# Attention stretch of a hybrid encoder layer: the rounding of q and of the w_out tiles moves from ScalarE to GpSimd, and the split of the next q moves to the first head of a pass

### What is the reference?

```python
def layer(x, c, conv_buf, h0, k_past, v_past, ik_past, ...):
    hn = rms_norm(x, g_norm) * (1.0 + scale) + shift
    u = hn @ w_in                       # 1024 x 5192
    xa, za, q, k, v, zb, iq, ik, iw = jnp.split(u, IN_OFFSETS, axis=-1)
    h, h_last = rg_lru(causal_conv(xa, ...), ...)
    ya = rms_norm(h, g_a) * silu(za)
    # per block of 128 queries: indexer scores, top-k keys, attention over these keys
    score = sum_h iw[t, h] * relu(iq[t, h] . ik[s])
    idx = top_k(score, topk)            # 256 (prompt), 144 (sample)
    ob = softmax(q . k[idx] * HEAD_DIM ** -0.5) @ v[idx]
    yb = rms_norm(ob, g_b) * silu(zb)
    y = concat([ya, yb]) @ w_out        # 2048 x 1024
    x_out = x + gate * y
# then rms_norm(x_out, g_final)
```

### What was edited?

GpSimd does both parts of the split of q (from the second pass on) and of the eight w_out tiles: it waits for the load, copies into the rounded tile, and then subtracts. ScalarE's two rounding instructions behind the last exponential of a pass go away, with their waits for the loads; its rounding of the first q stays. GpSimd's split of q of the next pass stands at the first head of a pass instead of the last, but for the first pass.

```diff
@@ GpSimd, split_q(p_)
+                if p_ >= 1:
+                    pool.wait_ge(q_in[g], 16 * (p_ // 2 + 1))
+                    if p_ >= 2:
+                        pool.wait_ge(qk_ready, GROUP * (p_ - 1))
+                    pool.tensor_copy(q_hi[:, heads, 0:rows_], q_raw[:, :, 0:rows_]).then_inc(q_hi_done, 1)
                 pool.wait_ge(q_hi_done, p_ + 1)
                 pool.tensor_tensor(q_lo[:, heads, 0:rows_], q_raw[:, :, 0:rows_], f32(q_hi[:, heads, 0:rows_]),
                                    ALU.subtract).then_inc(q_lo_done, 1)
@@ GpSimd, in the order of the attention
             for kind, n in attention_order():
                 if kind == "head":
                     p_ = n // GROUP
-                    if n % GROUP == GROUP - 1 and p_ + 1 < len(PASSES):
+                    if n % GROUP == (0 if n >= GROUP else GROUP - 1) and p_ + 1 < len(PASSES):
                         split_q(p_ + 1)
                     k = p_ - WO_PASS
                     if n % GROUP == GROUP - 1 and 0 <= k < KT:
+                        pool.wait_ge(wo_in[k % 2], 16 * (k // 2 + 1))
+                        pool.tensor_copy(woa_hi[:, k, :], wo_raw[:, k % 2, :]).then_inc(wo_hi_done, 1)
                         pool.wait_ge(wo_hi_done, k + 1)
                         pool.tensor_tensor(woa_lo[:, k, :], wo_raw[:, k % 2, :], f32(woa_hi[:, k, :]),
                                            ALU.subtract).then_inc(wo_lo_done, 1)
@@ ScalarE
-            def split_q(p_):
...
-                act.wait_ge(q_in[g], 16 * (p_ // 2 + 1))
-                if p_ >= 2:
-                    act.wait_ge(qk_ready, GROUP * (p_ - 1))
-                nc.scalar.activation(q_hi[:, heads, 0:rows_], q_raw[:, :, 0:rows_], ACT.Copy).then_inc(q_hi_done, 1)
@@ ScalarE, exponentials(n), behind the exponential
-                p_ = n // GROUP
-                if n % GROUP == GROUP - 1 and p_ + 1 < len(PASSES):
-                    split_q(p_ + 1)
-                k = p_ - WO_PASS
-                if n % GROUP == GROUP - 1 and 0 <= k < KT:
-                    act.wait_ge(wo_in[k % 2], 16 * (k // 2 + 1))
-                    nc.scalar.activation(woa_hi[:, k, :], wo_raw[:, k % 2, :], ACT.Copy).then_inc(wo_hi_done, 1)
@@ ScalarE, before the attention
                 if m == 6:
-                    split_q(0)
+                    i, g = PASSES[0]
+                    rows_ = tile_at(i)[1]
+                    act.wait_ge(q_in[g], 16)
+                    nc.scalar.activation(q_hi[:, GROUP * g:GROUP * (g + 1), 0:rows_], q_raw[:, :, 0:rows_],
+                                         ACT.Copy).then_inc(q_hi_done, 1)
```

More of the change, by code:

```diff
@@ L1301, in _ @@
             lru_step(7, True)
-            def split_q(p_):
-                i, g = PASSES[p_]
-                rows_ = tile_at(i)[1]
-                heads = slice(GROUP * g, GROUP * (g + 1))
-                act.wait_ge(q_in[g], 16 * (p_ // 2 + 1))
-                if p_ >= 2:
-                    act.wait_ge(qk_ready, GROUP * (p_ - 1))
-                nc.scalar.activation(q_hi[:, heads, 0:rows_], q_raw[:, :, 0:rows_], ACT.Copy).then_inc(q_hi_done, 1)
             def probs_of(u):
```

### What does the profiler show before the change?

One profiled execution on the slowest core, in us unless ns is written; L12 is line 12 of the kernel. 1 busy time (PEld: TensorE's weight loads), 2 busy tenths in 40 slices (PEclk: granted clock), 3 DMA queues, 4 the chain that ended last, 5 costly groups with the idle time before them and its releaser, 6 DMA issues.

```text
span 1089.5 us, 15866 instructions
## 1 busy us (share of the span) xinstructions
PE 1004.8 (92%) x5658; PEld 901.9 (83%) x5658; DVE 755.4 (69%) x1687; ACT 511.1 (47%) x857; POOL 386.3 (35%) x247
## 2 busy tenths in 40 slices
PE   5989999999999999999999956988898789999995
PEld 3678999999989999999999955677776578888773
DVE  1677888999972669999989993666666426543345
ACT  4435666112224777777763116667776425111110
POOL 0223567211112455555566722343322323222120
PEclk9989999999999999999999988999999989999998
DMA  9612001322351222222235303244323327332221
GB/s 300 207 43 70 20 2 60 101 80 81 101 142 47 78 66 67 68 75 83 83 99 181 99 28 110 69 111 105 92 76 97 78 58 241 94 100 87 78 68 58
DMA packets 128283, 100.79 MB, mean 93 GB/s; under 512 B 12176, under 2 KB 119200, under 8 KB 128224
## 3 DMA queue, kind: packets, MB, share of 16 engines
q1 hardware_dynamic: 128224, 100.04, 31.1%
HBM read 74.04 MB, written 25.99 MB: 92 GB/s over the span
## 4 chain that ended last, share of the span: by engine, by line
PE 74%; DVE 11%; ACT 5%; issue 4%; DMA 2%; SPq 1%; POOL 1%; DVEq 0%; ACTq 0%
PE ps L589 22%; PE ps L590 21%; PE ps L591 21%; PE ps L1774 2%; DMA q_raw<-q_scratch 2%; PE ps L1504 2%; PE ps L1598 2%; DVE tie_rank L2133 2%; PE ps L1599 1%; PE ps L1489 1%; DVE bias L2064 1%; PE ps L1667 1%; DVE bias L2138 1%; DVE pt_lo L2273 1%; DVE tie_eq L2136 1%
## 5 line engine op out<-in xcount | busy, mean ns | idle before, releaser
L589 PE MATMUL ps<-h_hi,w_hi 128*128 128x364 f32 (+1 forms) x984 | 325.5, 331 | 4.8 <-DVE h_lo L1960 4.1
L590 PE MATMUL ps<-h_lo,w_hi 128*128 128x364 f32 (+1 forms) x984 | 324.4, 330 | 0.0
L591 PE MATMUL ps<-h_hi,w_lo 128*128 128x364 f32 (+1 forms) x984 | 324.1, 329 | 0.0
L2064 DVE TENSOR_SCALAR_CACHE_REDUCE bias<-scores,thr,pick 128x1024 bf16<-128x1024 f32 (+6 forms) x217 | 210.0, 968 | 0.0
L908 POOL TENSOR_TENSOR w_lo<-w_raw,w_hi 128x1024 fp32r<-128x1024 f32 (+1 forms) x41 | 100.1, 2443 | 297.5 <-ACT w_hi L1102 227.5
L589 PEld LDWEIGHTS ps<-h_hi,w_hi 128*128 128x128 f32 (+1 forms) x984 | 184.6, 188 | 7.1 <-issue 4.2
L590 PEld LDWEIGHTS ps<-h_lo,w_hi 128*128 128x128 f32 (+1 forms) x984 | 184.8, 188 | 2.0
L591 PEld LDWEIGHTS ps<-h_hi,w_lo 128*128 128x128 f32 (+1 forms) x984 | 184.6, 188 | 0.7
L1021 POOL TENSOR_TENSOR y_lo<-y_raw,y_hi 128x1024 fp32r<-128x1024 f32 (+1 forms) x18 | 41.7, 2319 | 125.6 <-ACT y_hi L1383 125.6
L1117 ACT ACTIVATE stage<-ps 128x364 f32<-128x364 f32 (+1 forms) x54 | 24.4, 473 | 113.6 <-PE ps L591 113.5
L1102 ACT ACTIVATE w_hi<-w_raw 128x1024 fp32r<-128x1024 f32 (+1 forms) x41 | 43.2, 1054 | 54.7 <-PE ps L591 52.5
(11 more groups left out here) (261 smaller groups left out, 2088.6 us busy)
## 6 DMA issues: line engine op xcount, KB each, us to landing
w_raw<-in_w_in SPq DMA_DIRECT2D x40, 512.0 KB, 4.6
w_mod_raw<-in_w_mod SPq DMA_DIRECT2D x8, 1024.0 KB, 12.6
y_raw<-y_scratch SPq DMA_DIRECT2D x16, 512.0 KB, 4.4
wo_raw<-in_w_out SPq DMA_DIRECT2D x10, 512.0 KB, 4.9
q_scratch<-stage SPq DMA_DIRECT2D x8, 546.0 KB, 3.6
y_scratch<-y_a SPq DMA_DIRECT2D x8, 546.0 KB, 3.6
zb_scratch<-stage SPq DMA_DIRECT2D x8, 546.0 KB, 3.8
x_in<-in_x_prompt SPq DMA_DIRECT2D x8, 512.0 KB, 8.1
```

The lines of the kernel that those rows point to most:

```text
L589: nc.tensor.matmul(out, w_part_hi, x_hi, start=first, stop=False)
L590: nc.tensor.matmul(out, w_part_hi, x_lo, start=False, stop=False)
L591: return nc.tensor.matmul(out, w_part_lo, x_hi, start=False, stop=last)
L2064: counted[i] = choose(V.tensor_scalar(bias[0:r, bias_at(i):bias_at(i) + n], tile_scores(i), limit, start, op, ALU.add, accum_out=cell(coun ...
```

### How long did it take before?

| | |
|---|---|
| median of 3 runs | 1088.55 us (1088.21 to 1089.91) |
| profiled execution, its own time | 1091.28 us |
| profiled execution, span | 1089.5 us |
| mean granted clock of TensorE | 0.975 |
| TensorE matmul, busy | 1004.8 us (92%) |
| VectorE, busy | 755.4 us (69%) |
| ScalarE, busy | 511.1 us (47%) |
| GpSimd, busy | 386.3 us (35%) |

### What happened to the run time?

Faster: a run takes 1.2% less time than it did.

| | before | after |
|---|---|---|
| median | 1088.38 us (1086.33 to 1089.91, 4 runs) | 1074.95 us (1073.02 to 1077.91, 4 runs) |
| profiled execution, its own time | 1091.28 us | 1073.02 us |
| profiled execution, span | 1089.5 us | 1071.2 us |
| ScalarE, busy | 511.1 us | 496.2 us |
| GpSimd, busy | 386.3 us | 405.3 us |

The ratio is 0.9878, 95% interval 0.9856 to 0.9901: 13.4 us faster by the medians. The spans of the two profiled executions differ by more, 18.3 us, so what the traces show of terms is read with that in mind. Some of the 13.4 us may go with TensorE's clock: at a mean granted clock of 0.976 six executions of the kernel before took 1087.2 to 1088.5 us and one of the changed kernel 1077.9 us, about 10 us less. Whether the change raised the clock is not shown.

What follows compares the result with a forecast made beforehand. TensorE was taken as close to the limit in the attention, its waits mostly behind ScalarE. About 7, 4 and 2 us off those waits sum to 13 us: 1088.5 - 13 = 1075.5 us, range 1070 to 1083 us.

Steps and rivals of the forecast that it cites:

- the wait for the load: ScalarE near the attention's end, idle until q_raw lands (2.93 us shown); TensorE's 3.0 us wait was to go wholly.
- TensorE's wait for pt_lo: Attention, 670 to 880 us: TensorE waited 9.5 us for pt_lo, behind ScalarE; about 7 us should go.
- TensorE's waits of about 1 us a pass: Attention: TensorE's waits for pt_lo of about 1 us, behind ScalarE's queue, should go nearly wholly.
- 4 off inv_rows: Attention, 670 to 880 us: of TensorE's 6.9 us wait for inv_rows, about 4 us should go.
- the wait for q_lo: Attention, 670 to 880 us: about 2 of TensorE's 5.8 us should go; q of small passes still lands late.
- I put nothing of this on the path: GpSimd's added copies, some 17 of q and eight of w_out, done early in a pass, were to cost nothing.
- the way to end slower: Pass ends: GpSimd delays VectorE's y_b, 1.8 us in each of 17 passes, 30 us; some 1105 us; slower 0.05.
- the 13 us of the sum: Attention: total expected off TensorE's waits for pt_lo, inv_rows and q_lo, about 7, 4 and 2 us.

### Why the forecast of 1075.5 us was right, and which step of it was not

**The main cause.** The kernel became 13.4 us faster because ScalarE no longer rounds q, and no longer waits for it to land, between the last exponential of a pass and the copies that TensorE needs next. With the rounding of w_out put back on ScalarE, so that only q was moved, the kernel took 1074.62 us, 13.8 us less than before and the whole gain; with q put back and only w_out moved, it took 1087.45 us against 1088.38 us before.

**What the wait is worth.** The forecast gave the wait for the load about 5 us: 3.0 us of TensorE's wait for pt_lo and 2 us of that for q_lo. With ScalarE made to wait for q again, without rounding it, the kernel took 1082.72 us, 7.8 us more than the changed one. Of this, 5.2 us lie in the four passes before the last, where q lands late; TensorE's granted clock was lower there as well, and its part is not separated. Another 2.4 us arose in the first pass, where the added wait moved a table load of 1.28 us on ScalarE behind its wait for TensorE; neither the kernel before nor the changed one has that delay. So the wait that the change removed was worth about 5 us, as forecast.

**What the rounding of q is worth.** The forecast took TensorE's waits of about 1 us a pass as nearly all removable. In four long passes, from the seventh to the eleventh o_norm (VectorE writes one o_norm at the end of each pass), where TensorE's granted clock was 1.00 in both kernels, a pass fell by 0.52 us with q alone moved (55.90 to 53.83 us for the four). That is the time from the start of q_hi to the start of the next instruction on ScalarE in the kernel before (0.52 us). Over the twelve passes up to the thirteenth o_norm this would be some 6 us, an estimate from these four. In the four passes after that, q alone gave 6.5 us (54.75 to 48.27 us). Together that is some 12.7 of the 13.8 us.

**The waits added up as forecast, by other parts.** The forecast wanted 7 us off TensorE's wait for pt_lo, 4 off inv_rows and 2 off q_lo, 13 in all. The trace shows 5.6, 6.7 and 0.7 us, 13.0 in all; that the sums agree so closely while the parts do not is luck. That the wait for q_lo stays was half seen: q of the short passes still lands late, whoever waits for it.

**The step that failed: "I put nothing of this on the path".** GpSimd's added work was called free, since it would be done early in a pass, away from the end, where VectorE multiplies y_b (o_norm by silu(zb)). For w_out it was neither: the edit moves only the split of q to the first head and leaves that of w_out at the last, and q landed late. In the fifth to seventh pass it landed so late that the w_out split ran while VectorE wanted to multiply y_b, which took 2.03, 1.95 and 1.60 us there against 0.86, 0.86 and 0.69 us before. So the w_out half of the change, about 1 us of ScalarE's time in each of eight passes, brought nothing: 1074.95 us with it, 1074.62 us without. The passes show both sides of it. From the fourth to the seventh o_norm, with the two longest of these y_b, the changed kernel was 0.55 us slower than the one with w_out back on ScalarE (32.41 against 31.86 us); in the next four passes it was 1.64 us faster (52.19 against 53.83 us). Two runs show that the cause is the collision, not that woa_hi was off the path: with GpSimd's w_out split moved behind the sums of the ended pass, y_b fell from 9.04 to 5.26 us in the eight passes and the kernel to 1070.91 us; and with q on ScalarE the same move took y_b from 20.59 to 5.25 us and the kernel from 1087.45 to 1079.07 us. The mechanism named as the way to end slower, GpSimd holding up y_b, was at work, at 3.1 us of y_b in sum and not the 30 us of that bound. That the number came out right is in part luck: with the collision gone the same work off ScalarE was worth 17.5 us, more than the 13 us of the sum, and the collision, put at nothing, took 4.0 us of it back.

The Trainium skill has the rule: the page "SBUF — State Buffer", in "Who interferes with whom", says that a VectorE instruction with two SBUF inputs contends with a GpSimd instruction that reads SBUF. It calls the shared port pair an exclusive lock and says that issue order decides who blocks. The traces agree: y_b, with both inputs in SBUF, started 1.35 us into GpSimd's w_out subtraction of 2.40 us (woa_lo) and ended 0.55 us after it, where it takes 0.69 us alone; o_norm, with one input in PSUM, took 0.68 us beside the same GpSimd work.

**What did not matter.** Splitting q at the first head of a pass rather than the last: with the split put back at the last head the kernel took 1074.35 us. In one pass of each (the seventh) the load of q is issued 1.0 us after y_b ends, with the split at either head as in the kernel before, and GpSimd waits for it in either place.

**What is open.** The gains do not simply add. Against before, q alone gave 13.8 us, w_out alone without the collision 9.3 us, both without it 17.5 us; presumably each takes away a part of the same wait between the last exponential and the next copy, which no run shows by itself. How that overlap splits by pass was not tried.

### What carries over to other kernels?

When an in-order engine stands between two uses of the bottleneck, take away both its waits for loads and its work there: here the wait was worth about 5 us and the rounding of q some 6 us (an estimate). GpSimd waits for q instead, and whether it did so from the first head of a pass or from the last made no difference that could be measured. When work moves to GpSimd, look not only at whether GpSimd has time, but at which VectorE instructions with both inputs in SBUF run at that moment, and place the work where there are none; here the same instructions, moved by a few us, were worth 4.0 us, and 8.4 us in the kernel with q on ScalarE. And put back each half of a change alone before crediting either: two halves can be worth 13.8 and 0.9 us and 13.4 together.

### What did the runs show of the hardware that was not expected?

GpSimd rounded as fast as ScalarE: 0.61 us against 0.61 us for 128x512, and 1.04 against 1.05 us for 128x1024; its subtractions of the same tiles, with two inputs, took 1.27 and 2.40 us. VectorE's product of two inputs of 128x512, y_b, took 0.69 us alone. The Trainium skill's page "GPSIMD Engine Reference", in "Engine selection", says as much of GpSimd beside VectorE: one input at roughly line rate, two inputs about twice as slow. The trace agrees for two inputs, at 1.8 times (1.27 against 0.69 us).

The hold works both ways. Where y_b ended at 740.07 us, GpSimd's first add of o_sq (the squares of a pass's output, with two inputs), begun at 739.48 us, took 1.20 us; alone it took 0.74 us in the kernel before. In the fifth and sixth pass of the changed kernel, where y_b was held longest, it took 1.17 and 1.18 us.

The hold does not show as a wait: y_b is listed as busy for the whole of its 1.60 us, so it is seen in the length of single instructions and not in a view of waits.
